# Outputs of a gated feed-forward's first two pieces by seven half-sized products

### Which function is being tuned?

```python
D_MODEL, SEQ, DEPTH, D_FF, D_FF_2 = 1024, 512, 2, 2816, 4096

def rmsnorm(x, g):
    xf = x.astype(jnp.float32)
    y = xf * lax.rsqrt(jnp.mean(xf * xf, axis=-1, keepdims=True) + EPS)
    return (y * g.astype(jnp.float32)).astype(x.dtype)

def swiglu(h, w_in, w_out):
    gu = h @ w_in
    a, b = gu[..., :D_FF], gu[..., D_FF:]
    return (jax.nn.silu(a) * b) @ w_out

def first_block(x, ...):
    for l in range(DEPTH):
        x = x + 0.5 * swiglu(rmsnorm(x, norm_ffn1[l]), w_ffn1_in[l], w_ffn1_out[l])
        h = rmsnorm(x, norm_mix[l])
        x = x + mixing_sublayer(h, w_in[l], ...)
        x = x + 0.5 * swiglu(rmsnorm(x, norm_ffn2[l]), w_ffn2_in[l], w_ffn2_out[l])
    return rmsnorm(x, norm_final)

def second_block(x, mem, ...):
    ...
    hm = _rmsnorm(x, g_mlp)
    x = x + jnp.square(jax.nn.relu(hm @ w_mlp_in)) @ w_mlp_out
    return _rmsnorm(x, g_final)
```

### What was edited?

The gated feed-forwards go in pieces of 8, 8 and 6 hidden tiles. The output groups of the first two pieces are made by seven products; their input forms are made from each hidden pair as it is finished (`pair_forms`, `pair_high`, `pair_low`, `pair_form_high`, `pair_form_low`, in three steps that stand in three beats), with the hidden tiles of odd and even number taken as the two halves. The first two gate groups of the next piece come ahead of a piece's output groups. The output of the last piece stays plain, and so does the last input group of each gated feed-forward. The temporaries are six tiles for five, and the raw buffers beside the first three are five for eight. The load of the memory tokens has another place and another time.

```diff
-NTMP = 5
+NTMP = 6
 FOX_ROOM = (4, 5, 6, 7, 14, 15)
 MORE_TMP = 3
 HID = 12
 QUARTER = UNIT // 2
 LEFT, RIGHT = slice(0, S // 2), slice(S // 2, S)
 FORMS = ("difference", "second", "third", "fourth")
-MORE_RAW = 8
+MORE_RAW = 5
+PAIRED = 8
+PAIR = 3 * (S // 2) + 2 * S
 PLAIN_FIRST = {"ffn1_in0": (8, 0), "ffn2_in0": (3, 0), "ffn1_in1": (3, 0), "ffn2_in1": (3, 0), "mlp_in": (4, 0, 0)}
-PLAIN_LAST = {"ffn2_in1": (0, 1)}
+PLAIN_LAST = {"mlp_in": 0}
 FORM_DELAY = {"ffn1_in0": (9, 16 * 6)}
...
 
 def by_products(name, piece, n_groups):
 
-    return [PLAIN_FIRST[name][piece] <= i < n_groups - PLAIN_LAST.get(name, (0,) * 3)[piece] for i in range(n_groups)]
-
-
-def swiglu_groups(first, count):
-    out = []
-    for j in range(first, first + count, 2):
-        out += [[j, j + 1], [FF // P + j, FF // P + j + 1]]
-    return out
+    return [PLAIN_FIRST[name][piece] <= i < n_groups - PLAIN_LAST.get(name, 1) for i in range(n_groups)]
+
+
+def gated_pieces(n_hidden):
+
+    return [(a, min(PAIRED, n_hidden - a)) for a in range(0, n_hidden, PAIRED)]
+
+
+def gated_steps(n_hidden):
+
+    pieces, steps = gated_pieces(n_hidden), []
+    for p, (first, n) in enumerate(pieces):
+        for q, j in enumerate(range(first, first + n, 2)):
+            if not p or q >= 2:
+                steps.append(("in", [j, j + 1], p))
+            steps.append(("in", [n_hidden + j, n_hidden + j + 1], p))
+        if p + 1 < len(pieces):
+            then = pieces[p + 1][0]
+            steps += [("in", [j, j + 1], p + 1) for j in (then, then + 2)]
+        steps.append(("out", None, p))
+    return steps
+
+
+def plain_steps(n_hidden):
+    steps = []
+    for p, (first, n) in enumerate(ffn_pieces(n_hidden)):
+        steps += [("in", g, p) for g in pairs(first, n)] + [("out", None, p)]
+    return steps
...
+            def forms():
+                st["pair_form"] = self.add("pair_form", 4)
+                self.item("pair_forms", st=st, hid_units=self.hid_open)
+                st["hi"] = self.add("hid_hi")
+                self.item("pair_high", st=st, hid_units=self.hid_open)
+                self.later.append(middle)
+
+            def middle():
+                st["form_high"], st["lo"] = self.add("hid_hi"), self.add("hid_lo")
+                self.item("pair_form_high", st=st)
+                self.item("pair_low", st=st)
+                for place in st["out"]["places"]:
+                    place.over_at("hid_lo", st["lo"])
+                self.later.append(end)
+
+            def end():
+                st["form_low"] = self.add("hid_lo")
+                self.item("pair_form_low", st=st)
+                self.hid.ready[j] = self.hid.ready[j + 1] = st["form_low"]
+            self.later.append(forms)
+
+        for kind, tiles, piece in steps:
+            first, n = pieces[piece]
             last = first + n == n_hidden
             scaled_out = gated or not last
-            held, awaiting = {}, set()
-
-            def evict_in(outs, units, pair, first=first, held=held, awaiting=awaiting, apart=False,
-                         scaled_out=scaled_out):
+            paired = gated and not last
+
...
+                if paired:
+                    st = dict(gated=part["gated"], pair=(outs[0][0] - n_hidden - first) // 2,
+                              out=dict(ring="tmp", b=places[0].b, places=places))
+                    pair_steps(st, outs[0][0] - n_hidden - first)
+                    return
+
...
+            def finish_residual(st, j):
+                st["rooted"] = self.add("rooted")
+                v = self.add("dve_evict")
+                self.item("finish_residual", st=st, j=j, v=v, scale=scale, rstd=self.vals["rstd", "rstd"])
+                for place in st["out"]["places"]:
+                    place.over_at("dve_evict", v)
+
+            if kind == "in":
+                mine = [step for step in steps if step[0] == "in" and (gated or step[2] == piece)]
+                by_seven, ends = seven[n_in], tiles is mine[-1][1]
+                n_in += 1
...
                     awaiting.add(j)
-                    self.seven_products(w_in, out, lambda st, j=j: finish_silu(st, j))
+                    self.seven_products(w_in, self.inp, out, lambda st, j=j, finish_silu=finish_silu: finish_silu(st, j))
                 else:
-                    closing = i >= len(groups) - (1 if gated else 2)
-                    self.seven_products(w_in, out, lambda st, j=j, closing=closing: finish_hidden(st, j, closing))
-            tied = bool(self.left)
-            if last and tables is not None:
-                self.hooks.extend([lambda: None] * 5 + [lambda: self.load_tables(tables)])
-            if last and before_last is not None:
-                before_last()
-            self.gemm(w_out, n, out_groups[last] if out_groups else pairs(0, DT), self.hid,
-                      self.evict_residual(scale, after if last else None, scaled_out), tied=tied)
-            assert not self.left
+                    closing = tiles in [step[1] for step in mine[-2:]]
+                    self.seven_products(w_in, self.inp, out, lambda st, j=j, closing=closing,
+                                        finish_hidden=finish_hidden: finish_hidden(st, j, closing))
+                continue
+            if paired:
+                assert sorted(self.hid.ready) == list(range(n))
+                for j in range(0, DT, 2):
+                    places = self.tmp.take_pair()
+                    self.seven_products(w_out, self.hid, dict(ring="tmp", b=places[0].b, places=places),
+                                        lambda st, j=j, finish_residual=finish_residual: finish_residual(st, j))
+            else:
+                tied = gated or bool(self.left)
+                if last and tables is not None:
+                    self.hooks.extend([lambda: None] * 2 + [lambda: self.load_tables(tables)])
+                if last and before_last is not None:
+                    before_last()
+                self.gemm(w_out, n, out_groups[last] if out_groups else pairs(0, DT), self.hid,
+                          self.evict_residual(scale, after if last else None, scaled_out), tied=tied)
+                assert not self.left
+            self.hid_open = self.hid.through
+            self.hid.ready = {}
         if self.many_banks:
             self.close_banks()
...
                         pe.wait_ge(S_["st_combined" if which == "c22" else "st_copied"], part["st"][which])
-                    if formed.get("form_lo", 0) < part["version"]:
-                        formed["form_lo"] = part["version"]
-                        pe.wait_ge(S_["form_lo"], part["version"])
+                    lows = "form_lo" if part["src"] == "in" else "hid_lo"
+                    if formed.get(lows, 0) < part["version"]:
+                        formed[lows] = part["version"]
+                        pe.wait_ge(S_[lows], part["version"])
                     ps = bank[part["bank"]][:, 0:S // 2]
                     for k in range(TT):
-                        hi, lo = moving(part["form"], k)
+                        hi, lo = (moving if part["src"] == "in" else moving_hidden)(part["form"], k)
                         at = slice(part["at"] + k * P, part["at"] + (k + 1) * P)
                         wh, wl = w_hi[:, i % SPLIT, at], w_lo[:, i % SPLIT, at]
                         for step, (x, y) in enumerate(((hi, wh), (lo, wh), (hi, wl))):
...
                     act.activation(pair, pair, ACT.Silu).then_inc(S_["silu"], 1)
+                elif kind == "pair_high":
+                    st = it["st"]
+                    act.wait_ge(S_["gated"], st["gated"])
+                    if it["hid_units"]:
+                        act.wait_ge(S_["unit_used"], it["hid_units"])
+                    act.activation(pair_hi[:, st["pair"], PAIR_VALUES], pair_values(st["out"]),
+                                   ACT.Copy).then_inc(S_["hid_hi"], 1)
+                elif kind == "pair_form_high":
+                    st, cut = it["st"], slice(S + S // 2, PAIR)
+                    act.wait_ge(S_["pair_form"], st["pair_form"])
+                    act.activation(pair_hi[:, st["pair"], cut], pair_raw[:, st["pair"], cut],
+                                   ACT.Copy).then_inc(S_["hid_hi"], 1)
                 elif kind == "hidden_high":
                     act.wait_ge(S_["gated"], it["st"]["gated"])
...
                     else:
                         dve.scalar_tensor_tensor(pair, pair, 0.0, pair, ALU.max, ALU.mult).then_inc(S_["gated"], 1)
+                elif kind == "pair_forms":
+                    st = it["st"]
+                    raws, pair = pair_raw[:, st["pair"], :], out_pair(st["out"])
+                    last, first = pair[:, 0, :], pair[:, 1, :]
+                    made = st["pair_form"] - 4
+                    dve.wait_ge(S_["gated"], st["gated"])
+                    if it["hid_units"]:
+                        dve.wait_ge(S_["unit_used"], it["hid_units"])
```

(132 more changed lines are left out.)

3 lines of the change are left out of this document (added).

### What did one profiled run look like?

One profiled execution on the slowest core, in us unless ns is written; L12 is line 12 of the kernel. 1 busy time (PEld: TensorE's weight loads), 2 busy tenths in 40 slices (PEclk: granted clock), 3 DMA queues, 4 the chain that ended last, 5 costly groups with the idle time before them and its releaser, 6 DMA issues.

```text
span 3069.1 us, 44013 instructions
## 1 busy us (share of the span) xinstructions
PE 3046.6 (99%) x17286; PEld 2619.2 (85%) x17286; DVE 1889.9 (62%) x3016; ACT 1351.5 (44%) x2101; POOL 395.0 (13%) x387
## 2 busy tenths in 40 slices
PE   9999999999999999999999999999999999999998
PEld 7989887788999989898877789999788877888997
DVE  6658636565866677486355557667756555564674
ACT  5435335434544455254344335435556433352442
POOL 0011104002101021011031021010301000110011
PEclk9999999999999999999999999999999999999999
DMA  6255322223836355453222226364322233235252
GB/s 211 82 160 148 129 89 70 76 82 118 210 114 181 107 159 144 144 158 131 90 75 69 77 89 189 117 179 121 116 96 87 86 100 100 100 103 167 87 151 83
DMA packets 131373, 368.10 MB, mean 120 GB/s; under 512 B 15120, under 2 KB 25744, under 8 KB 130460
## 3 DMA queue, kind: packets, MB, share of 16 engines
q1 hardware_dynamic: 107552, 322.28, 30.6%
q0 software_dynamic: 23616, 43.00, 8.3%
HBM read 363.08 MB, written 5.29 MB: 120 GB/s over the span
## 4 chain that ended last, share of the span: by engine, by line
PE 96%; DVE 2%; ACT 1%; issue 1%; DMA 0%; SPq 0%; POOL 0%; POOLq 0%; ACTq 0%; DVEq 0%
PE bank L2062 58%; PE bank L2091 16%; PE score_ps L2091 8%; PE score_ps L2062 4%; PE out_ps L2091 3%; PE out_ps L2062 2%; PE score_ps L1889 1%; PE out_ps L1922 1%; PE turn_ps L1900 1%; PE out_ps L1941 1%; PE score_ps L1931 1%; PE score_ps L1963 1%; DVE w_lo L2579 0%; PE score_ps L2013 0%; PE turn_ps L1909 0%
## 5 line engine op out<-in xcount | busy, mean ns | idle before, releaser
L2579 DVE TENSOR_TENSOR w_lo<-raw,w_hi 128x1024 fp32r<-128x1024 f32 (+1 forms) x366 | 453.6, 1241 | 539.5 <-ACT w_hi L2124 537.8
L2124 ACT ACTIVATE w_hi<-raw 128x1024 fp32r<-128x1024 f32 (+1 forms) x366 | 370.4, 1015 | 516.8 <-PE bank L2062 342.1
L2062 PE MATMUL bank<-in_hi,w_hi 128*128 128x512 f32 x1392 | 567.6, 408 | 2.8 <-DVE silu_t L2878 1.8
L2062 PE MATMUL bank<-in_hi,w_lo 128*128 128x512 f32 x1392 | 544.1, 391 | 0.0
L2062 PE MATMUL bank<-in_lo,w_hi 128*128 128x512 f32 x1392 | 543.4, 390 | 0.0
L2572 DVE TENSOR_TENSOR w_lo<-raw_more,w_hi 128x512 fp32r<-128x512 f32 (+1 forms) x320 | 277.2, 880 | 124.2 <-ACT w_hi L2136 124.2
L2062 PEld LDWEIGHTS bank<-in_hi,w_hi 128*128 128x128 f32 x1392 | 261.5, 188 | 78.5 <-issue 21.0
L2062 PEld LDWEIGHTS bank<-in_hi,w_lo 128*128 128x128 f32 x1392 | 261.2, 188 | 57.1
L2062 PEld LDWEIGHTS bank<-in_lo,w_hi 128*128 128x128 f32 x1392 | 262.0, 188 | 52.4 <-issue 2.4
L2136 ACT ACTIVATE w_hi<-raw_more 128x512 fp32r<-128x512 f32 (+1 forms) x320 | 243.7, 778 | 126.1 <-PE bank L2062 109.5
L2062 PE MATMUL bank<-hid_hi,w_hi 128*128 128x512 f32 x676 | 264.3, 391 | 2.7 <-DVE w_lo L2579 2.7
(11 more groups left out here) (444 smaller groups left out, 6622.1 us busy)
## 6 DMA issues: line engine op xcount, KB each, us to landing
raw_more<-w_ffn_in SPq DMA_DIRECT2D x134, 512.0 KB, 5.1
raw<-w_mix SPq DMA_DIRECT2D x90, 512.0 KB, 3.5
raw<-w_ffn_out SPq DMA_DIRECT2D x80, 512.0 KB, 3.5
raw<-w_mixb SPq DMA_DIRECT2D x58, 512.0 KB, 3.5
raw_more<-w_ffn_in POOLq DMA_DIRECT2D x105, 256.0 KB, 4.4
raw<-w_ffn_in SPq DMA_DIRECT2D x41, 512.0 KB, 6.5
raw<-w_mlp_out SPq DMA_DIRECT2D x28, 512.0 KB, 3.5
raw_more<-w_mlp_in SPq DMA_DIRECT2D x23, 512.0 KB, 6.2
```

The source lines that it names most:

```text
L2062: mm = pe.matmul(ps, lhs, rhs, start=first and step == 0, stop=last and step == 2, skip_group_check=True)
L2124: act.activation(w_hi[:, i % SPLIT, cut], raw_at(ld)[:, cut], ACT.Copy).then_inc(S_["hi_split"], 1)
L2579: dve.tensor_tensor(w_lo[:, i % SPLIT, cut], raw_at(ld)[:, cut], w_hi[:, i % SPLIT, cut].bitcast(F32), ALU.subtract).then_inc(S_["lo_split ...
```

### How fast was the old version?

| | |
|---|---|
| median of 3 runs | 3071.2 us (3071.03 to 3072.61) |
| profiled execution, own time | 3070.84 us |
| its span in the trace | 3069.1 us |
| PE busy | 3046.6 us (99%), 17286 matmuls |
| PEld (weight loads, beside PE) | 2619.2 us (85%) |
| DVE busy | 1889.9 us (62%) |
| ACT busy | 1351.5 us (44%) |
| POOL busy | 395.0 us (13%) |
| granted TensorE clock | 0.997 |
| chain that ended last | PE 96%, DVE 2%, ACT 1%, issue 1% |

### What did the forecast say?

It took TensorE to set the pace, with VectorE deciding how much gain stays: 26.5 us off and 2.5 us back made -24 us, 3047; 5 us of short stalls gave 3052 us, 3045 to 3068 in 8 cases of 10.

### Did it help?

The edit cost 1.2% of the run time.

The kernel with the change takes 3109.31 us (median of 4 runs, 3105.87 to 3111.56) against 3071.11 us before: a ratio of 1.0124, 95% interval 1.0112 to 1.0136, slower by 38 us. The profiled execution took 3107.38 us.

The account below looks back on a forecast made before the run.

Parts of the forecast that it names:

- TensorE sum: TensorE's matmul time: 26.5 us off for converted output pairs, 2.5 us added for plain input groups; -24 us, to 3047.
- short stalls: TensorE waiting behind VectorE's bursts: about 0.15 us on each of the 32 pairs, 5 us in all.
- 32 converted pairs: Outputs of two pieces in four feed-forwards, 4 pairs each; 0.83 us gained per pair, 26.5 us off the path.
- VectorE's load: VectorE beside gate and value product groups: 20.5 us of operations, level with TensorE; some 93% busy expected since ends overlap.
- 768-column split: VectorE's split in the new forms: about 0.95 us, estimated between the 512 and 1024 rows.
- The way to a slower time: Weights: eight raw buffers for eleven serve 111 product groups; 0.3 us wait each would cost 33 us, time 3080 us.
- three plain input groups: Last input group, formerly by products, becomes plain in three feed-forwards: 3 x 0.83 = 2.5 us added.

### Why was the prediction wrong?

It forecast 3052 us, from a TensorE sum of -24 us and 5 us of short stalls; 3109.3 us were measured, against 3071.1 before.

**Main cause.** The change makes TensorE wait for VectorE in two places where it had hardly waited, and neither has to do with the products' own pace. First, the forms of a piece's last hidden pair are made in three steps behind its gating, started 4.6, 3.5 and 1.5 us apart, and end 2.73 us after TensorE wants them, at seven of the eight first output groups. With that pair begun a beat earlier (a beat is a block of at most 24 matmuls), and its values not held up for its forms, the kernel took 3084.1 us, 25.2 less. Second, in pieces of 8, 8 and 6 hidden tiles the last piece's output groups last only 36 x 0.227 = 8.2 us. At the first feed-forward's end VectorE started on successive ones at 346.5, 353.3, 361.2 and 369.6 us, up to 8.4 apart, so it made up little of the delay that it began with (some 7 us behind TensorE): it came to the last one 5.5 us after TensorE had gone on, where it was 2.4 us in the kernel before, and the next stage waited. Those pieces with plain outputs, so without any of the gain, took 3092.9 us, 22 more than before. With the last piece made 8 tiles long, and the first 6, the time was 3077.2 us, 15.7 less, and VectorE was 2.4 us behind again.

In steps from one kernel to the next, the 38 us are 22 lost by the pieces and what came with them, 8.9 gained by the 32 converted pairs with their forms early, and 25 lost by the late forms.

**The step that failed** is the term "short stalls", about 0.15 us on each of the 32 pairs, 5 us in all; it stood for everything that VectorE could cost. VectorE's load was estimated well (some 93%; a window of the change shows 18.37 of 20 us), and the 768-column split took the estimated 0.95 us. The Trainium skill, page "VectorE: DVE Perf Modes", in its section on the errata of SBUF-sourced operations, gives (N+151)/0.96 ns for an fp32 addition of two tensors. For 768 columns that would be 957 ns, as an estimate by that page, and the trace agrees with 950 for a subtraction. But a share of busy time says nothing of when an operation ends: the forms of the last pair had no slack at the piece's border, and one wait there was 2.7 us, eighteen times the forecast stall. Between the borders the stalls were under-sized as well. With the forms early, the 32 converted pairs gained 8.9 us in place of 26.5 against the same pieces with plain outputs, so some 18 us were lost (3 of them in longer waits at the ends of the feed-forwards). With 16 pairs converted in pieces of 6, 8 and 8, 4.4 of 13.3 us were left. Either way that is about half a microsecond a pair, not 0.15. In the second of these kernels sixteen late starts inside the products, of 0.3 to 0.7 us, make up 7.3 of the 8.9 us lost.

**The TensorE sum** (0.83 us a pair, 24 us in all) held in its price: the new matmuls run at 0.12 us each. The busy time fell by 2.6 us only, but about 15 us of half clock stand in it. As a forecast of the time the sum failed, because it counted matmuls and left out the change's other half, that pieces of 12 and 10 became 8, 8 and 6. The output groups of the last piece fell from 60 matmuls to 36 with the same work for VectorE behind each, and the sum had no term for that.

**The clock** was not in the sum. After four of the seven late first groups, and at each end of a feed-forward, the granted clock went to half for a few microseconds: behind the wait at 240 us, 28 matmuls were done in 6.8 us, and 59 in the next 6.8. In all that is 34 us in nine stretches, where the kernel before has one of 3.4; the 31 us more at half clock cost some 15 us of work. These are part of the two losses above and not a third one: with the last piece longer, the clock fell at none of the first three ends. The Trainium skill, page "TensorE: Matmul & The Clock Gate", in a table of its Part 1 has the clock at 1.2 and 2.4 GHz; the windows agree, at 0.50 and 1.00.

**The way to a slower time** that was named, eight raw buffers instead of eleven starving 111 product groups, did not happen: TensorE's only wait for a transfer is 1.7 us for the recurrence weights, and that stood before. The slowdown came by a road that was not named.

Open: which of the two edits that start the last pair's products earlier did the work, since they ran together; what makes the short waits between the borders, since making the forms in two beats did not take them away but cost 8 us; and some 4 us that the pieces of 6, 8 and 8 with plain outputs take beyond the three plain input groups, with longer waits (5.5 us for 1.9) where the memory tokens, whose load was moved, are worked in.

### What carries over to other kernels?

When work is moved off the engine that sets the pace, look at the borders as well as at the average: for the last item ahead of a stage that needs all of them, add up the steps from its finish to its use, and compare the sum with the time that is there (here it fell 2.7 us short). When the pieces of a loop are cut anew, price the shortest piece again on the other engines: their work per output does not shrink with the piece (here up to 8.4 us behind 8.2 us of matmuls). And where a second engine is about nine tenths busy, expect to lose a part of the gain to short waits; here a third of it was left.

### What did the runs show of the hardware?

Waits of the same length did not cost the same: behind the 2.74 us at 240 us TensorE's granted clock was 0.50 for 6.8 us, behind the 2.73 us at 991 us it stayed at 1.00 (window 991 to 1011 us above).

A VectorE operation can take nearly twice its time beside a GpSimd addition. Timeline of VectorE in the change's trace, and of GpSimd under it:

```profile
355.93 0.75 DVE L2703 SCALAR_TENSOR_TENSOR in_lo<-xT,vec,in_hi 128x512 fp32r<-128x512 f32 x1 [0.19 <-ACT in_hi L2260]
357.06 1.33 DVE L2703 SCALAR_TENSOR_TENSOR in_lo<-xT,vec,in_hi 128x512 fp32r<-128x512 f32 x1 [0.39 <-ACT in_hi L2260]
```

```profile
356.49 3.06 POOL L2591 TENSOR_TENSOR ssum<-ssum,tmp 128x512 f32<-128x512 f32 x2 [4.24 <-ACT tmp L2253]
```

The same `in_lo` operation took 0.75 us alone and 1.33 us while GpSimd added to `ssum`. That is part of what fills VectorE at the end of a feed-forward, in the kernel before as well (1.35 us at 353 us).
